# A streaming encoder step on one core: block 6 of both first experts beside the ring of weight places

## What was changed

Block 13, block 6 of expert 1, no longer goes through the ring in the first pass. It is loaded in two halves of 512 KB, the gate columns into `apart_gate` (at 118784, the lower half of `wexp_high`'s memory), ahead of blocks 5 and 6, and the up columns into `apart_up` (at 176128, where `act_t` will stand), after block 18 and a wait for the router's third result. Blocks 14 to 18 move one place down, to 12 to 16. Place 17 is left empty in the first lap, so block 18 comes with the other early loads and its late load goes. Blocks 19 to 23 keep their places. `early_ring` gives 17 for the blocks with unit + n from 30 to 35. The two sorting tiles `sorted_` and `left` move off the memory at 176128. `weights` now hands out 512 columns, so that a block may lie in two tiles.

```diff
 def landings(place):
+    if place % RINGS == RINGS - 1:
+        return place // RINGS
...
 def first_place(n):
-    return n if n < BESIDE else n - 1
+    return n if n < BESIDE else n - 2 if n <= RINGS else n - 1
...
+        apart = [at("apart_gate", 118784, [P, D]), at("apart_up", 176128, [P, D])]
...
-        sorted_ = at("sorted", 176128, [P, NE])
-        left = at("left", 176256, [P, NE])
+        sorted_ = at("sorted", 183840, [P, NE])
+        left = at("left", 183968, [P, NE])
...
             sp.wait_ge(mrg_ready, CB)
+            sp.dma_start(apart[0][:], exp_one((BESIDE + 1) % 2, BESIDE // 2)[:, 0:D]).then_inc(beside_landed, 16)
             load_expert(5)
             load_expert(6)
...
             load_expert(11)
-            load_expert(13)
+            load_expert(14)
             sp.wait_ge(unit_used, MIX_U)
-            for n in range(14, RINGS):
+            for n in range(15, RINGS + 1):
                 load_expert(n)
+            sp.wait_ge(logits_mm, TT)
+            sp.dma_start(apart[1][:], exp_one((BESIDE + 1) % 2, BESIDE // 2)[:, D:2 * D]).then_inc(beside_landed, 16)
...
-                return lambda n: RINGS + 1 if unit + n < RINGS + BESIDE else RINGS
+                return lambda n: RINGS + 1 if unit + n < RINGS + BESIDE else RINGS - 1 if unit + n < 2 * RINGS else RINGS
-            load_pass(LOADS[1], 0, second, early_ring(LOADS[1]), end=8)
-            sp.wait_ge(combined, TT)
-            load_expert(RINGS)
-            load_pass(LOADS[1], 0, second, early_ring(LOADS[1]), begin=8)
+            load_pass(LOADS[1], 0, second, early_ring(LOADS[1]))
...
-                def weights(k, x):
+                def weights(k, x, at_):
                     if first and experts * k + x == BESIDE:
-                        return beside
+                        return beside[:, at_:at_ + UC]
+                    if first and experts * k + x == BESIDE + 1:
+                        return apart[at_ // D][:, at_ % D:at_ % D + UC]
...
-                        if first and experts * k + x == BESIDE:
-                            pe.wait_ge(beside_landed, 16)
+                        if first and experts * k + x in (BESIDE, BESIDE + 1):
+                            pe.wait_ge(beside_landed, 3 * 16)
```

More of the change, by code:

```diff
@@ L1706, in place @@
                     return unit + experts * k + x if fine else unit + 2 * (experts * (k // 2) + x) + k % 2
-                def weights(k, x):
+                def weights(k, x, at_):
                     if first and experts * k + x == BESIDE:
-                        return beside
-                    return wexp[place(k, x) % RINGS]
+                        return beside[:, at_:at_ + UC]
+                    if first and experts * k + x == BESIDE + 1:
+                        return apart[at_ // D][:, at_ % D:at_ % D + UC]
+                    return wexp[place(k, x) % RINGS][:, at_:at_ + UC]
                 def landed(k):
                     for x in range(experts):
-                        if first and experts * k + x == BESIDE:
-                            pe.wait_ge(beside_landed, 16)
+                        if first and experts * k + x in (BESIDE, BESIDE + 1):
+                            pe.wait_ge(beside_landed, 3 * 16)
                             continue
@@ L1751, in experts_pass @@
                             i_ = pe.matmul(ps[s0:s0 + w, b, :], xt[:, k, s0:s0 + w],
-                                           weights(k, x)[:, at_:at_ + UC], start=k == 0, stop=k == CB - 1)
+                                           weights(k, x, at_), start=k == 0, stop=k == CB - 1)
                             if k == CB - 1 and b == 2 and (n == 0 if half else n == len(strips(shape)) - 1):
@@ L1818, in experts_pass @@
                             act_ = act_t[:, k % 4, SLOTS * (k // 4):SLOTS * (k // 4) + SLOTS] if half else act_t[:, k, s0:s0 + w]
-                            i_ = pe.matmul(ps[s0:s0 + w, 6 + c, :], act_, weights(CB + m, x)[:, D * kk + UC * c:D * kk + UC * c + UC],
+                            i_ = pe.matmul(ps[s0:s0 + w, 6 + c, :], act_, weights(CB + m, x, D * kk + UC * c),
                                            start=k == 0, stop=k == CB - 1)
```

## The computation

```
x = x + W_out( sigmoid(gate_a) * A + sigmoid(gate_b) * B )     # the mixer: A from RG-LRU, B from spatial gating
h = RMSNorm(x)
logits = h @ w_router + b_router;  the 4 largest of 32, softmax -> gates
for each expert e, on the tokens that chose it:
    gate, up = split(h @ w_gate_up[e] + b_gate_up[e])           # 1024 x 2048 weights
    act = (clip(up, -7, 7) + 1) * min(gate, 7) * sigmoid(1.702 * min(gate, 7))
    x += gates[:, e] * (act @ w_down[e] + b_down[e])            # 1024 x 1024 weights
y = RMSNorm_final(x)
```

## Where the time went without the edit

| | us |
|---|---|
| median of three runs (lowest, highest) | 1216.59 (1215.15, 1217.0) |
| the profiled execution | 1215.63 |
| its span | 1213.5 |
| TensorE busy in it | 1175.4 (97%) |
| VectorE, ScalarE, GpSimd busy | 392.3, 232.8, 82.7 |

### Its profile

One profiled execution on the slowest core, in us unless ns is written; L12 is line 12 of the kernel. 1 busy time (PEld: TensorE's weight loads), 2 busy tenths in 40 slices (PEclk: granted clock), 3 DMA queues, 4 the chain that ended last, 5 costly groups with the idle time before them and its releaser, 6 DMA issues.

```text
span 1213.5 us, 16290 instructions
## 1 busy us (share of the span) xinstructions
PE 1175.4 (97%) x6511; PEld 667.1 (55%) x6511; DVE 392.3 (32%) x667; ACT 232.8 (19%) x399; POOL 82.7 (7%) x243
## 2 busy tenths in 40 slices
PE   9999999999999999899999989999999998999997
PEld 7999999985535354343434343535445343553533
DVE  5648587654252413021211111111212111121213
ACT  5533783233101010000101010101001010110103
POOL 4100000010101001101100010101011010110000
PEclk9999999999999999899999999999999999999999
DMA  7543246589999999999999999999999999999996
GB/s 232 176 154 111 98 139 235 206 318 376 419 422 427 426 427 424 425 427 426 424 428 427 426 424 421 421 420 427 426 429 424 427 426 427 427 425 428 426 424 248
DMA packets 55391, 443.70 MB, mean 366 GB/s; under 512 B 5356, under 2 KB 5452, under 8 KB 24336
## 3 DMA queue, kind: packets, MB, share of 16 engines
q1 hardware_dynamic: 53952, 439.91, 88.1%
q0 software_dynamic: 1216, 2.68, 0.9%
q10 hardware_dynamic: 144, 0.04, 0.0%
HBM read 440.63 MB, written 1.98 MB: 365 GB/s over the span
## 4 chain that ended last, share of the span: by engine, by line
PE 84%; DMA 12%; issue 1%; DVE 1%; ACT 1%; POOLq 0%; POOL 0%; ACTq 0%; DVEq 0%; SPq 0%
PE ps L1751 30%; PE ps L1819 18%; DMA wexp<-in_w_gate_up_dram 12%; PE ps L1643 7%; PE ps L1380 7%; PE ps L1382 7%; PE ps L1381 7%; PE ps L1659 2%; PE ps L1660 1%; PE ps L1693 1%; PE ps L1651 1%; PE ps L1763 1%; PE ps L1605 0%; DMA rows<-in_conv_w_dram 0%; PE ps L1698 0%
## 5 line engine op out<-in xcount | busy, mean ns | idle before, releaser
L1751 PE MATMUL ps<-wexp,xt 128*64 128x512 f32 (+1 forms) x2048 | 462.0, 603 | 16.8 <-DMA wexp<-in_w_gate_up_dram 11.7
L1751 PEld LDWEIGHTS ps<-wexp,xt 128*64 128x64 f32 (+1 forms) x2048 | 144.7, 132 | 261.4 <-issue 260.7
L1819 PE MATMUL ps<-wexp,act_t 128*64 128x512 f32 (+1 forms) x1104 | 227.0, 593 | 4.2 <-issue 4.2
L1819 PEld LDWEIGHTS ps<-wexp,act_t 128*64 128x64 f32 (+1 forms) x1104 | 82.1, 131 | 134.2 <-issue 134.1
L1278 DVE TENSOR_TENSOR y<-y,ps 128x1024 f32<-128x1024 f32 x51 | 60.8, 1219 | 209.4 <-PE ps L1660 200.5
L838 ACT ACTIVATE g<-g 128x512 f32<-128x512 f32 x33 | 20.8, 630 | 546.3 <-DVE g L1292 546.3
L1380 PE MATMUL ps<-act_h,split 128*128 128x384 f32 x352 | 117.8, 335 | 0.0
L1382 PE MATMUL ps<-act_h,split 128*128 128x384 f32 x352 | 117.6, 334 | 0.0
L1381 PE MATMUL ps<-act_l,split 128*128 128x384 f32 x352 | 117.6, 334 | 0.0
L1643 PEld LDWEIGHTS ps<-pick,xn 128*128 128x128 f32 x768 | 91.1, 196 | 14.8 <-issue 14.8
L1643 PE MATMUL ps<-pick,xn 128*128 128x128 f32 x768 | 94.1, 283 | 1.7 <-POOL pick L589 1.7
(11 more groups left out here) (327 smaller groups left out, 969.8 us busy)
## 6 DMA issues: line engine op xcount, KB each, us to landing
wexp<-in_w_gate_up_dram SPq DMA_DIRECT2D x92, 2048.0 KB, 25.6
wexp<-in_w_down_dram SPq DMA_DIRECT2D x48, 2048.0 KB, 27.3
wexp<-in_w_gate_up_dram SPq DMA_DIRECT2D x38, 1024.0 KB, 25.7
wexp<-in_w_down_dram SPq DMA_DIRECT2D x20, 1024.0 KB, 12.9
raw<-in_w_in_dram SPq DMA_DIRECT2D x19, 1024.0 KB, 5.1
wexp_low<-in_w_gate_up_dram SPq DMA_DIRECT2D x17, 1024.0 KB, 26.3
wexp_high<-in_w_gate_up_dram SPq DMA_DIRECT2D x16, 1024.0 KB, 24.4
wexp_low<-in_w_down_dram SPq DMA_DIRECT2D x5, 1024.0 KB, 22.2
```

Source lines behind the costliest of these rows:

```text
L1751: i_ = pe.matmul(ps[s0:s0 + w, b, :], xt[:, k, s0:s0 + w], weights(k, x)[:, at_:at_ + UC], start=k == 0, stop=k == CB - 1)
L1819: i_ = pe.matmul(ps[s0:s0 + w, 6 + c, :], act_, weights(CB + m, x)[:, D * kk + UC * c:D * kk + UC * c + UC], start=k == 0, stop=k == CB - 1)
```

## Measured

Run time stayed within half a per cent, up by 0.38%.

The change makes the kernel slower: 1220.76 us, median of 8 runs (1219.81 to 1221.41), against 1215.63 us of the kernel before (8 runs, 1214.56 to 1217.0); ratio 1.0038, 95% interval 1.0029 to 1.0047. The forecast was 1220.7 us, +4.1 us; measured are +5.1 us by the medians, +3.5 to +5.7 us by the interval. The profiled execution took 1221.07 us with a span of 1218.9 us, 5.4 us over that of before.

What follows compares the result with a forecast made beforehand. DMA transfers were taken as the bound. Transfers 2.5 to 4.9 us late, taken as +4.1 us, gave 1215.63 + 4.1 = 1219.7 us, or 1220.7 us on the median's footing; range 1216.5 to 1222.5 us.

Steps and rivals of the forecast that it cites:

- What bounds the kernel: Whole run: TensorE follows the DMA transfers after about 616 us, so a lag at 350 us reaches the end.
- The early loads: First lap: block 13's gate half costs 0, up half adds 1.23 us, block 18's move saves 2.46; net 1.23 us ahead.
- The later waits: Second pass's 2048 KB loads 3 to 5 wait one step longer; pair 4 issues 11.3 us later, engines dry from 326.5 us.
- How late pair 4 lands: After its issue at 329.2 us: landing at 336.4 to 338.8 us, leaving the transfers 2.5 to 4.9 us late.
- two thirds of the way to the upper end: Point chosen between transfer lags of 2.5 and 4.9 us near 330 us: +4.1 us.
- clean bound: Pair 4 after the empty queue lands like a lone load: 7.2 us after issue, at 336.4 us.
- The old pair 5's 9.6 us: Issue-to-landing time before the change, at the same moment on an almost empty queue; put pair 4 at 338.8 us.
- All that follows is the same in the same order: After pairs 4 and 5: loads unchanged, engines full, so the 2.5 to 4.9 us lag is never won back.
- Where the lag comes out: TensorE's waits: none added until 616 us, about 4 us more after it.
- Clean restart: Pair 4 lands at 336.4 us after the empty queue: +2.5 us, 1219.1 us; chance 0.15.
- Lag swallowed: TensorE's 97% is the bound and idle bytes are made up: 1216.6 us, within 1 us; chance 0.09.
- Transfers stay fed: Queue lasts past 331 us across the gathering: 1.23 us gain stays, 1215.4 us, or 1214.1 us; chance 0.08.

Runs made afterwards that it cites:

- early_alone: Changed kernel's early loads on the kernel before, without the later waits (empty place 12 instead of 17): 1216.64 us, 0.4 us over before.
- no_block13: Changed kernel without both loads of block 13, so 1024 KB fewer are moved: 1220.55 us, 4.3 us over before.
- late_waits: Kernel before with only the later waits: second-pass loads 3, 4 and 5 wait one step longer, nothing loaded earlier: 1220.16 us, 3.9 us over before.
- place17_early: Changed kernel with the half of pair 6 for place 17 issued early, after the down-bias matmuls: 1217.72 us, 1.5 us over before.
- split_pairs: Changed kernel with pairs 3 to 5 as two 1024 KB loads each, issued when each place is free: 1217.95 us, 1.7 us over before.
- fed_queue: Changed kernel with both place 17 loaded early and pairs 3 to 5 split in two loads each: 1215.74 us, 0.5 us under before.

## Review

### Why the prediction was right, and where its sum was off

**What bounds the kernel: right.** In all thirteen traces the span ends 13.4 to 14.7 us after the last weight landing, while the landing itself moves over 8 us. And a lag at 350 us is the lag at 1195 us: 4.3 us at both ends of the two stretches of 845 us above.

**The early loads cost nothing and gain nothing: right in effect.** `beside` went out at 268.9 us for the 268.6 us said, TensorE's first expert matmul stayed at 286 us, and early_alone shows no loss. Ahead of the dry stretch the transfers were ahead as the sum has it: at 318 us the changed kernel had 0.55 MB fewer to come (means of three traces), 1.3 us for the 1.23 us said. The 1.23 us that I had for the gate half lay ahead of the dry stretch, which takes it back; no_block13 shows the same with 2.46 us.

**The later waits: right, and shown.** Pair 4 at 329.3 us (said 329.2), pair 3 landing at 318.1 + 8.2 = 326.3 us (said 326.5), the engines dry until pair 4's bytes come. late_waits has the loss with this one line, and place17_early, split_pairs and fed_queue take it away in steps.

**How late pair 4 lands: mis-sized, and the +4.1 us met in part by luck.** The step was "I take two thirds of the way to the upper end ... +4.1 us". Pair 4 landed 7.7 us after its issue in the first trace (7.7 and 7.8 us in the other two), so near the clean bound of 7.2 us and not at 8.8 us. By that landing, 337.0 us for the 336.4 us of the clean bound, the sum would have been 2.5 + 0.6 = 3.1 us, which is what pair 7's landing shows in the first traces (351.8 us against 348.7 us). But the lag that the rest of the run inherits is the one in bytes, 4.1 us in the first traces and 4.3 us by the means: before the change more of the loads behind pair 7 had been moved when it landed. I had not counted that, and the choice of two thirds stood in for it by luck. Why the loads lie closer together before the change was not tested. The old pair 5's 9.6 us were the wrong neighbour: it went out when the queue still held a rest, and 1.2 us of its time were a wait behind pair 4. The row of a smaller load on a truly empty queue was nearer. Here the Trainium skill, "DMA: Bandwidth & Descriptors", section "Anatomy of one DMA", was a little closer than my choice: its formula, fitted for loads that GpSimd issues (SP issued these), gives an estimate of 6.8 us for a lone pair, 0.9 us under the 7.7 us of the trace, where my choice lay 1.1 us over it.

**"All that follows is the same in the same order": right.** The bytes and the order are the same, and they take the same time, 359.3 MB in 845 us. Between two landings it can look otherwise: from pair 7 to the last landing the changed kernel needs 1.9 us more. A part of that shows at once. The next load, issued at 339.5 us before and 339.6 us after, took 14.1 us before and 18.1 us after:

```profile
wexp<-in_w_down_dram SPq DMA_DIRECT2D x1, 2048.0 KB, 18.1
```

It lands 4.2 us later than before, where pair 7 landed 3.1 us later; the load that landed near 497 us is again 3.1 us late. The landings jump, the transfers do not. What in the 16 engines makes a landing jump is not in these traces and stays open.

**Where the lag comes out: missed.** The prediction had no wait before 616 us and about 4 us more after it. All three traces of the changed kernel have a wait of 2.7 us or more between 580 and 600 us (0.2, 0 and 0 us before), and after 616 us the waits are only 1.3 us more (means 18.1 and 16.8 us). The reserve ran out sooner than was said. For the time it makes no difference, since the transfers set it.

**The rivals.** Clean restart: its restart was nearly right, its total was not (+2.5 us, measured +5.1). Lag swallowed: no, the 4.3 us at 350 us are there at 1195 us, and the end came 5.1 us later. Transfers stay fed: no, but fed_queue shows that this rival's condition was the right one: bytes that reach past 331 us.

**The clock at the end.** In the first trace of after TensorE's last wait is 2.9 us long, and the 32 matmuls behind it take 8.78 us at 1125.40 us, where 32 such matmuls take 7.02 us at a granted clock of 1.00 (at 1104.83 us in the first trace of before). The granted clock of this stretch (third number from the end) is 0.81, so a part of it ran at the lower of the two levels, 1.2 of 2.4 GHz:

```profile
1125.40:1134.20 8.80, 8.80 (x33) 3.23 (x33) 1.52 (x3) 0.63 (x1) 0.00 (x0) 0.81 1.01 430
```

In the third trace of before the same thing happens (start, us, what):

```profile
1089.17 30.78 DMA wexp<-in_w_gate_up_dram
...
1120.09 8.78 PE ps L1751 x32
```

In the kernel before's first trace the last wait came at 1150 us and no such row ends its chain. In six of the thirteen traces the last wait in the chain ends at 1120 to 1126 us, and the span ends 14.6 to 14.7 us after the last landing; in the other seven it ends at 1147 to 1156 us, and that tail is 13.4 to 14.0 us. So 0.6 us or more of a single trace goes with which wait comes last; both kernels show both.

### What to carry to other kernels

When transfers are the bound, count the bytes that can be on the queue at the emptiest moment, not the bytes loaded early: a place beside a ring that lets the ring free nothing in some step makes the next loads wait, and what was gained ahead of a dry queue is lost in it. Follow each load's release condition through the change as a number, before and after, and look for the longest stretch of the consumer in which it frees nothing (here the gathering, 318 to 329 us); that stretch needs a full queue. And measure a lag in bytes still to come and not by the landing of one load: here the landings put the same lag anywhere from 3.0 to 5.0 us, and a total that was met hid a term that was not.

### What the runs showed that was not expected

The time from pair 7's landing to the last landing differs by 1 to 2 us between programs that move the same bytes in nearly the same order, although the bytes keep step: landings alone would have put down to the edit a loss that the transfers do not have. And 2048 KB fewer in a stretch that looked full gave back 2.9 us at the last landing where 4.9 us of transfer time were taken out, because the shorter queue ran low from 385 to 390 us (share 0.73): the same thing that the change did in the first pass, one pass later.
